# Latent heads scored from rounded halves in a two-block transformer kernel

**Trace summary.** How to read it: one execution, slowest core, us unless ns; L and a number is a source line. 1 busy time by engine, 2 the same in 40 slices (tenths; PEclk the granted TensorE clock), 3 DMA queues, 4 the chain that set the end, 5 groups by cost and what they waited for, 6 DMA issues and landing times.

```text
span 3061.3 us, 36144 instructions
## 1 busy us (share of the span) xinstructions
PE 2929.3 (96%) x13426; PEld 2325.9 (76%) x13426; DVE 1456.3 (48%) x2032; ACT 1093.6 (36%) x1780; POOL 223.7 (7%) x166
## 2 busy tenths in 40 slices
PE   8878999989999999999999999999999999999998
PEld 5667777768778888667778888888886677778887
DVE  5653257744344433555454443544434555354432
ACT  4512234433242222565443222333223655432321
POOL 0000000000010012100220002200022000120011
PEclk9998899989999999999999999999999999999999
DMA  3100121103322233111212222222323111222232
GB/s 121 62 14 8 66 83 56 53 31 96 107 101 98 97 107 123 40 46 42 66 60 98 98 101 98 84 96 97 106 90 109 35 49 35 70 89 96 96 107 78
DMA packets 68361, 238.04 MB, mean 78 GB/s; under 512 B 10272, under 2 KB 12448, under 8 KB 67616
## 3 DMA queue, kind: packets, MB, share of 16 engines
q1 hardware_dynamic: 66240, 227.87, 22.2%
q10 hardware_dynamic: 2016, 8.77, 0.8%
HBM read 234.51 MB, written 2.10 MB: 77 GB/s over the span
## 4 chain that ended last, share of the span: by engine, by line
PE 67%; DVE 3%; ACT 2%; issue 1%; DMA 0%; DVEq 0%; ACTq 0%
PE bank L373 18%; PE bank L374 18%; PE bank L375 18%; PE bank L846 3%; PE bank L872 2%; PE bank L652 2%; PE bank L858 2%; PE bank L625 1%; PE bank L1476 1%; ACT L_probs L916 1%; DVE L_scores L964 0%; PE bank L1453 0%; PE bank L226 0%; PE bank L1396 0%; DVE L_area L1770 0%
## 5 line engine op out<-in xcount | busy, mean ns | idle before, releaser
L373 PE MATMUL bank<-L_h_hi,L_w_hi 128*128 128x512 f32 x1776 | 706.3, 398 | 13.5 <-DVE L_weight_ring_low L367 9.7
L375 PE MATMUL bank<-L_h_hi,L_weight_ring_low 128*128 128x512 f32 x1776 | 694.2, 391 | 0.0
L374 PE MATMUL bank<-L_h_lo,L_w_hi 128*128 128x512 f32 x1776 | 693.9, 391 | 0.0
L361 ACT CAST L_w_hi<-L_weight_ring 128x1024 fp32r<-128x1024 f32 (+2 forms) x292 | 326.1, 1117 | 911.6 <-PE bank L375 904.4
L367 DVE TENSOR_TENSOR L_weight_ring_low<-L_weight_ring,L_w_hi 128x1024 fp32r<-128x1024 f32 (+2 forms) x292 | 392.7, 1345 | 384.6 <-ACT L_w_hi L361 384.5
L373 PEld LDWEIGHTS bank<-L_h_hi,L_w_hi 128*128 128x128 f32 x1776 | 335.2, 189 | 90.8 <-issue 15.8
L374 PEld LDWEIGHTS bank<-L_h_lo,L_w_hi 128*128 128x128 f32 x1776 | 335.3, 189 | 75.3 <-issue 6.2
L375 PEld LDWEIGHTS bank<-L_h_hi,L_weight_ring_low 128*128 128x128 f32 x1776 | 335.0, 189 | 70.0
L373 PE MATMUL bank<-L_act_hi,L_w_hi 128*128 128x512 f32 x704 | 273.9, 389 | 0.0
L374 PE MATMUL bank<-L_act_lo,L_w_hi 128*128 128x512 f32 x704 | 273.9, 389 | 0.0
L375 PE MATMUL bank<-L_act_hi,L_weight_ring_low 128*128 128x512 f32 x704 | 273.9, 389 | 0.0
(11 more groups left out here) (312 smaller groups left out, 3757.4 us busy)
## 6 DMA issues: line engine op xcount, KB each, us to landing
L_weight_ring<-ffn_in SPq DMA_DIRECT2D x176, 512.0 KB, 3.2
L_weight_ring<-ffn_out SPq DMA_DIRECT2D x64, 704.0 KB, 4.0
B_weight_ring<-w_sqk SPq DMA_DIRECT2D x24, 512.0 KB, 3.2
B_weight_ring<-w_dn SPq DMA_DIRECT2D x16, 512.0 KB, 3.2
B_weight_ring<-w_gate SPq DMA_DIRECT2D x16, 512.0 KB, 3.2
L_weight_ring<-w_sna_qk SPq DMA_DIRECT2D x16, 512.0 KB, 3.2
L_weight_ring<-w_mix_out SPq DMA_DIRECT2D x16, 512.0 KB, 3.3
B_weight_ring<-w_sv SPq DMA_DIRECT2D x12, 512.0 KB, 3.2
```

The costliest lines, as they stand in the source:

```text
L361: e.copy(hv.high(at)[:, 0:width], sh.ring[:, at % RING, 0:width]).then_inc(hv.w_hi_done, 1)
L373: e.matmul(out, a_hi, b_hi, start=start, stop=False)
L374: e.matmul(out, a_hi, b_lo, start=False, stop=False)
L375: return e.matmul(out, a_lo, b_hi, start=False, stop=stop)
```

**Starting point.**

| | before |
|---|---|
| median of three runs | 3064.17 us |
| the profiled execution, its own time | 3063.52 us |
| its span in the profile | 3061.3 us |
| TensorE busy (PE) | 2929.3 us, 96% |
| TensorE weight loads (PEld) | 2325.9 us, 76% |
| VectorE busy (DVE) | 1456.3 us, 48% |
| ScalarE busy (ACT) | 1093.6 us, 36% |

**Task.**

```python
q = (rms_norm_2(cq, q_norm_g) @ w_uq).reshape(B, S, MLA_HEADS, MLA_QK)     # 8 heads of 96
kv = (rms_norm_2(ckv, kv_norm_g) @ w_ukv).reshape(B, S, MLA_HEADS, MLA_NOPE + MLA_V)
k_nope, v = jnp.split(kv, [MLA_NOPE], axis=-1)
k = jnp.concatenate([k_nope, k_rope], axis=-1)
q = rms_norm_2(q, q_gain)
k = rms_norm_2(k, k_gain)
...
def block(qi):                                   # 128 queries against all 512 keys
    s = jnp.einsum('bqhd,bkhd->bhqk', qi, k).astype(jnp.float32) * scale
    p = softmax_f32(s, v.dtype)
    return jnp.einsum('bhqk,bkhv->bqhv', p, v)
```

**Modification.** The query and the key of each latent head are now written as two rounded halves: VectorE multiplies once into the high half, once more into a full-precision scratch tile, and subtracts the one from the other for the low half. In later jobs the subtraction comes behind the beginning of the next job. The scores become three rounded products. The halves of two heads lie in the eight tiles that held the queries and keys of four heads. The windowed, neighbourhood and memory heads take their queries and keys from a new list of places, which partly share memory with those halves.

```diff
@@ jobs_dve_steps
                 e.wait_ge(jb.gained, seen.ready(jb.gained))
+                if "dest_halves" in job:
+                    e.wait_ge(jb.done, job["behind"])
...
                 e.wait_ge(jb.rstd, seen.ready(jb.rstd))
+                if "dest_halves" in job:
+                    (hi, lo), own = job["dest_halves"], jb.g[0:QK2, b, 0:w]
+                    e.tensor_tensor(hi, own, jb.rs[0:QK2, b, 0:w], ALU.mult).then_inc(jb.halved, 1)
+                    e.tensor_tensor(jb.tmp[0:QK2, 0:w], own, jb.rs[0:QK2, b, 0:w], ALU.mult).then_inc(jb.halved, 1)
+                    continue
...
+        if j > 0 and "dest_halves" in jobs[j - 1]:
+            hi, lo = jobs[j - 1]["dest_halves"]
+            e.wait_ge(jb.halved, seen.ready(jb.halved, 2))
+            e.tensor_tensor(lo, jb.tmp[0:QK2, 0:jobs[j - 1]["width"]], hi.bitcast(F32),
+                            ALU.subtract).then_inc(jb.done, 1)
         yield
@@ attn_pe_steps, scores
-            e.matmul(banks[b][:, 0:nk], q, k, start=True, stop=True).then_inc(at_.scored, 1)
+            if isinstance(q, tuple):
+                mm = three_mm(e, banks[b][:, 0:nk], q[0], q[1], k[0], k[1], True, True)
+            else:
+                mm = e.matmul(banks[b][:, 0:nk], q, k, start=True, stop=True)
+            mm.then_inc(at_.scored, 1)
@@ layers_program
-        qk = sc.sb("qk", 8, T)
+        with ExitStack() as qk_memory:
+            qk = sc.sb("qk", 8, T, ctx=qk_memory)
+        qk_rounded = sc.sb("qk_rounded", 8, T, dtype=F32R)
...
-        odd_q = [cq[:, 0, :], cq[:, 1, :], ckv[:, 0, :], v_mla[:, 0, :]]
+        q_tile = lambda i: qk[:, i, :]
+        heads_at = [(cq[:, 0, :], cq[:, 1, :], ckv[:, 0, :]), (q_tile(0), q_tile(1), q_tile(2)),
+                    (q_tile(3), q_tile(4), q_tile(5)), (q_tile(6), q_tile(7), v_mla[:, 0, :])]
...
+            halves_at = lambda h, n: tuple(qk_rounded[0:QK2, 4 * (h % 2) + 2 * n + i, :] for i in range(2))
             for h in range(MLA_HEADS):
-                tile = 2 * (h % 4)
...
-                                     dest=(qk[:, tile, :], QK2), split=False,
+                                     dest_halves=halves_at(h, 0), behind=jobs_before + 2 * h, split=False,
```

More of the change, by code:

```diff
@@ L601, in __init__ @@
         self.roped = sc.sem("job_roped")
+        self.halved = sc.sem("job_halved")
         self.done = sc.sem("job_done", 2)
@@ L1197, in plan @@
                                      rows=(0, NOPE), width=T, ones=(ones, QK2), scale=1.0 / QK2, gain=g("mlak"),
-                                     dest=(qk[:, tile + 1, :], QK2), split=False))
+                                     dest_halves=halves_at(h, 1), behind=jobs_before + 2 * h + 1, split=False))
             h_parts = [[(k * P, (hv.h_hi[:, k, :], hv.h_lo[:, k, :])) for k in range(KT)]]
@@ L1202, in plan, with q_job @@
             pair = dict(split=False, rows=(0, P), ones=(ones64, P), scale=1.0 / DH)
-            def q_job(i, gain, parts, **more):
-                return dict(pair, parts=parts, halves=True, width=T, gain=gain, by=sh.rstd,
-                            dest_pair=(qk[:, 2 * i, :], odd_q[i]), **more)
+            def q_job(dests, gain, parts, **more):
+                return dict(pair, parts=parts, halves=True, width=T, gain=gain, by=sh.rstd, dest_pair=dests, **more)
             for i in range(4):
-                mix_jobs.append(q_job(i, scaled_qg[:, layer, 1 + i // 2:2 + i // 2], h_parts, grid=i >= 2, number=jobs_before + 1 + len(mix_jobs),
-                                      zeros=[(qk[DH:P, 2 * i, :], padded), (odd_q[i][0:DH, :], padded)]))
+                even, odd, key = heads_at[i]
+                mix_jobs.append(q_job((even, odd), scaled_qg[:, layer, 1 + i // 2:2 + i // 2], h_parts, grid=i >= 2, number=jobs_before + 1 + len(mix_jobs),
+                                      zeros=[(even[DH:P, :], padded), (odd[0:DH, :], padded)]))
                 mix_jobs.append(dict(pair, parts=h_parts, halves=True, width=T, gain=g("swak" if i < 2 else "nak"),
-                                     by=sh.rstd, dest=(qk[:, 2 * i + 1, :], P), grid=i >= 2,
+                                     by=sh.rstd, dest=(key, P), grid=i >= 2,
                                      number=jobs_before + 1 + len(mix_jobs)))
             mem_jobs = [dict(pair, parts=k_parts(1, KT, P, m_n, NMEM), width=NMEM, gain=g("memk"),
-                             dest=(qk[:, 2 * i + 1, :], P)) for i in range(2)]
+                             dest=(heads_at[i][2], P)) for i in range(2)]
             mem_jobs[0]["split"] = True
             mem_jobs[1]["needs"] = (v_done, (layer + 1) * (2 * TT + 2))
-            mem_jobs += [q_job(i, scaled_qg[:, layer, 3:4], mem_parts, number=jobs_before + len(mix_jobs) + 3 + i) for i in range(2)]
+            mem_jobs += [q_job(heads_at[i][0:2], scaled_qg[:, layer, 3:4], mem_parts, number=jobs_before + len(mix_jobs) + 3 + i) for i in range(2)]
             mem_jobs[2]["needs"] = (sh.h_done, layer * H_PER + 3 * KT)
@@ L1232, in units @@
                         if kind == "mla":
-                            tile = 2 * (h % 4)
-                            q, k = qk[0:QK2, tile, tok], qk[0:QK2, tile + 1, :]
+                            q, k = tuple(half[:, tok] for half in halves_at(h, 0)), halves_at(h, 1)
                             v = lambda kt, h=h: v_mla[:, kt, h * MLA_V:(h + 1) * MLA_V]
@@ L1238, in units @@
                         else:
[L1239 to L1242, removed]
+                            n = h // 2 + (2 if kind == "na" else 0)
+                            even, odd, k = heads_at[n]
+                            q = (odd if h % 2 else even)[:, tok]
+                            needs = [(jb.done, jobs_before + 2 * MLA_HEADS + 2 * n + 2), (padded, layer * 8 + 2 * n + 2)]
                         if kind in ("swa", "na"):
@@ L1257, in units @@
                             needs = [(jb.done, jobs_before + 2 * MLA_HEADS + 8 + 3 + h // 2)]
-                        out.append(dict(segs=[(q, k[:, k0 * P:k1 * P], (k1 - k0) * P, bias)],
+                        keys = k if kind == "mla" else k[:, k0 * P:k1 * P]
+                        out.append(dict(segs=[(q, keys, (k1 - k0) * P, bias)],
                                         vs=[v(kt) for kt in range(k0, k1)], slot=slot, dv=DH,
```

**After the run.** New time over old: 1.0063, so slower.

The changed kernel took 3081.62 us (median of four runs, 3080.85 to 3083.16) and the kernel before 3064.02 us (median of four, 3063.86 to 3064.51). The ratio is 1.0063, with a 95% interval of 1.0051 to 1.0075: 17.6 us slower, which is 0.6%. The profiled execution of the changed kernel took 3080.89 us and its span is 3079.1 us, 17.8 us above that of before.

What follows compares the result with a forecast made beforehand. It took TensorE to bound the latent heads' stretch in steady state (busy 40.00 of 40 us). Its terms summed as 3064.2 - 10.8 + 11.6 + 1.5 = 3066.5 us, range 3060 to 3075.

Steps and rivals of the forecast that it cites:

- The opening: At each layer's start, first row maxima 5.8 us later, TensorE waiting longer: 11.6 us in all, plus 1 to 2.
- The gain from the rounded products: Latent units' scores: three rounded products replacing one full-precision product save 0.18 us per unit, about 10.8 us in all.
- In steady state that fits into its idle time, and I expect no wait there: Latent units in steady state: VectorE's extra 1.45 us in each of 32 jobs causes no wait.
- The moved queries and keys: Padded queries and keys in new places: no count or size changes, their tiles are free by then; 0 us.
- The strongest way to the other side: Later VectorE also delays maxima in steady state, losing most of the gain there: near 3074 us; chance of slower 0.32.

**Why the prediction was wrong.**

The prediction was 3066.5 us, within the bound of no change (2%), with a range of 3060 to 3075; the kernel took 3081.62 us. It stayed within that bound, as 17.6 us are 0.6%, but 6.6 us above the range. The main cause of the 17.6 us is the work that VectorE got in each latent job. With that work alone, and the products as before, the kernel was 22.7 us slower than before; with the rounded products and the moved operands alone it was 5.8 us faster.

Units are numbered from 0 in each layer, the first 32 being the latent ones. "The opening" runs from the first projection of a mixer to the transposes of unit 2. "The turn to the windowed heads" is the part from unit 22 to 24, where the weights of the next heads are split while the last latent jobs are made.

- **The gain from the rounded products: nearly right in size, but not kept.** The prediction gave each unit 0.18 us and the whole 10.8 us. A unit became 0.165 us shorter, half of it in the transposes ahead of the products, and with no added work on VectorE the latent units gained 9.5 us in the trace. In the change, 5.0 us of that were left, outside the opening and the turn.
- **The opening: right, a little high.** The prediction let each of four jobs cost VectorE 1.45 us ahead of the first maxima, 11.6 us for both layers, and 1 to 2 us more for a slower TensorE. One job costs 1.32 us, the first transposes come 5.2 us later in each layer, and the opening costs 5.64 and 6.51 us, 12.1 in all. TensorE's wait grew from 1.83 to 6.78 us. With the first two heads' added work left out the kernel was only 2.2 us slower than before, so this is the larger part of the loss. With 24 products whose results nobody reads put into the wait, the granted clock stayed at 1.00 and 4.0 us came back. Of these the kernel before loses 1.7 as well, at the half clock behind its own wait in layer 1, so the half clock added 2.4 us.
- **"In steady state that fits into its idle time, and I expect no wait there": this step failed.** It put at nothing the waits of TensorE behind the first units. They cost 9.6 us at the turn, and 3.4 us more of the gain from unit 2 to 22 (1.6 us gained a layer, where the kernel without the added work gained 3.3). It was argued from a mean, VectorE busy 24.79 of 40 us in a stretch that lies in the middle of the latent heads. Where the latent heads end, the order also has strips of weights to split between the units, by ScalarE and then by VectorE, and there VectorE waits for ScalarE and ScalarE for VectorE. The kernel before had 1.9 us to spare in that chain. The added work moved the chain back by 2.85 us against TensorE, which then waited 1.08 and 0.52 us and went at half clock (0.51 in the 7 us from 1354, where the kernel before had 1.00). The turn cost 5.04 and 4.60 us. With the added work of the last two heads left out the loss there fell to 0.33 and 0.32 us, and the kernel was 10.6 us slower than before instead of 17.6. The middle is not free either: with the added work kept only in the four heads between the first two and the last two, the units from 2 to 22 gained 2.0 us a layer and not 3.3, and up to unit 32 the latent units gained 4.6 us less in both layers than with none.
- **The moved queries and keys: right.** They were put at 0, and the run that had them with the rounded products and without the added work shows no new wait.
- **The strongest way to the other side** was named, a later VectorE that delays maxima in steady state, but at 3074 us. It was priced as the loss of the gain only. At the turn the delay took 9.6 us, as much as the whole gain. The half clock that followed there was not what made it dear: in an execution of another kernel, with the added work in every job and 24 extra products in the opening, the clock stayed at 1.00 at the turn of layer 1, and from unit 22 to 26 it still lost 4.13 us, against 4.71 in the change.

Added up, the 15.1 us between forecast and measurement are the 9.6 us of the turn and the 5.8 us by which the gain outside the opening and the turn fell short (10.8 forecast, 5.0 measured), less the 1.0 us by which the opening was forecast too high; the remaining 0.7 us lie outside these parts.

By the Trainium skill, page "TensorE: Matmul & The Clock Gate", section "What's actually happening", a gate lets only a share of TensorE's clock pulses through when the engine has lately been little busy, and there are two levels. The traces agree: the granted clock stands at 0.50 or 1.00 in windows that lie wholly in one level, and filling the wait with products kept it at 1.00.

What stays open: with the added work of the first two heads left out 15.4 us came back, of which 2.6 lie outside the opening. With the rounded products alone the units gained 9.5 us and the kernel 5.8; that execution, and the one with the first two and the last two heads spared, lost 3.4 us between the two mixers. Both lie probably in stretches at half clock, which is not shown. Summed over windows of 3 us, length times (1 - granted clock) is 57.8 us in the trace before, 74.0 in the changed kernel's and 57.4 with the first two heads spared. It is no loss by itself, for in the openings much of it falls into TensorE's wait. From before to the changed kernel, 6.8 us of the difference lie in each layer's latent units (1.7 to 8.5, and 0 to 6.8), and the last 2.6 us elsewhere, at other places in each execution. Why they fall where they fall was not tried. Nor was it tried which jobs' added work makes up the 2.85 us at the turn.

**What to carry to other kernels.**

Work added to an engine that is only 60% busy is free only where its turn is not the last one waited for; go through the opening of each stage, where nothing is buffered yet, and through each place where two engines wait for each other in turn, and read there how long before its use a result is ready. Of such a chain, the spare time (here 1.9 us) is the number to set against the added work, not the mean busy share. And the added work is that of every job whose turn lies in the chain: one job's 1.32 us would have fitted, but the chain moved by 2.85 us. A lag is to be priced by all the waits that it makes, not by the first: at the turn a wait of 1.08 us came first, and four units further on 4.1 to 5.2 us were lost, once with the clock at 1.00 all the way and three times with a stretch at half clock.

**What the runs showed of the hardware.**

- A full-precision product of 512 columns held TensorE for 0.86 us, a rounded one for 0.227 us when it follows another rounded one, and 0.33 us when it follows full-precision transposes; but the transposes ahead of it were 0.09 us shorter (0.35 and 0.44). Counting either alone gives the wrong gain. The Trainium skill, page "FP8 and Floating Point Precision", section "TensorE Precision Notes", says that true FP32 takes four passes through the array; the trace agrees, with a ratio of 3.8.
- After 6.78 us of waiting TensorE stayed at half clock for some 5 us more, with the transposes at 1.12 and 1.06 us, where at the full clock they take 0.60.
- The same wait is not always followed by the lower clock. In the kernel before, a wait of 1.83 us in layer 1 was followed by a granted clock of 0.57 over 4 us, and one of 1.84 us at the same point of layer 2 by 1.00. At the turn to the windowed heads of layer 1, a wait of 1.08 us was followed by 7 us at 0.51 in the changed kernel, and by 1.00 in the kernel with 24 extra products in its opening.
- VectorE's operation that writes fp32r took 0.69 us for 96x512, the same as one that writes f32 (0.68).
